# Two read groups and two gate groups moved from the heads stage into the split-product stage

**Trace summary.** The page is one execution under the profiler, slowest core; times in us unless marked ns, Lnnn a source line. Parts: engine busy times, 40 slices in busy tenths (PEclk is TensorE's granted clock), DMA queues, the critical chain, the costliest instruction groups (busy, mean ns, idle before and its releaser), DMA issues.

```text
span 4273.8 us, 73218 instructions
## 1 busy us (share of the span) xinstructions
PE 3931.7 (92%) x29090; PEld 3624.4 (85%) x29090; DVE 2727.3 (64%) x5274; ACT 1866.1 (44%) x3547; POOL 137.0 (3%) x148
## 2 busy tenths in 40 slices
PE   8778998899999999999978889888998998999998
PEld 7536777899999988988978888887766998999998
DVE  5655564577677765658667777776644757656654
ACT  4244433455445443535433443343423445544544
POOL 0000000000000000000011111210000000000000
PEclk9779999999999999999999999999999999999999
DMA  6673334477777867846722222223533645656653
GB/s 188 215 232 113 115 111 145 148 222 235 242 235 232 267 187 255 281 143 214 215 76 69 60 66 59 65 59 93 148 103 113 212 158 163 194 194 194 195 195 131
DMA packets 418321, 699.05 MB, mean 164 GB/s; under 512 B 47385, under 2 KB 115642, under 8 KB 417596
## 3 DMA queue, kind: packets, MB, share of 16 engines
q1 hardware_dynamic: 356928, 623.01, 46.8%
q10 hardware_dynamic: 61052, 71.37, 5.0%
HBM read 664.28 MB, written 29.36 MB: 162 GB/s over the span
## 4 chain that ended last, share of the span: by engine, by line
PE 51%; DVE 9%; ACT 2%; issue 1%; ACTq 1%; POOL 0%; DMA 0%; DVEq 0%; POOLq 0%
PE acc L635 11%; PE acc L636 10%; PE acc L637 10%; PE acc L677 4%; PE bank L2088 2%; PE bank L2079 2%; PE bank L2086 1%; PE bank L2578 1%; PE acc L1884 1%; PE bank L635 1%; PE bank L636 1%; PE bank L637 1%; DVE weights_lo L610 1%; DVE level_masks L1740 0%; DVE arena L1918 0%
## 5 line engine op out<-in xcount | busy, mean ns | idle before, releaser
L610 DVE TENSOR_TENSOR weights_lo<-weights_ring,weights_hi 128x512 fp32r<-128x512 f32 x1760 | 1206.8, 690 | 847.9 <-ACT weights_hi L595 844.7
L595 ACT ACTIVATE weights_hi<-weights_ring 128x512 fp32r<-128x512 f32 x1760 | 1103.5, 630 | 1225.2 <-PE acc L637 1074.9
L636 PE MATMUL acc<-arena_halves,weights_hi 128*128 128x256 f32 (+2 forms) x3648 | 1032.7, 283 | 0.0
L635 PE MATMUL acc<-arena_halves,weights_lo 128*128 128x256 f32 (+1 forms) x3456 | 980.1, 284 | 21.6 <-DVE weights_lo L610 21.6
L637 PE MATMUL acc<-arena_halves,weights_hi 128*128 128x256 f32 (+1 forms) x3456 | 976.5, 283 | 0.0
L636 PE MATMUL acc<-moving_halves,weights_hi 128*128 128x256 f32 x3008 | 840.2, 279 | 0.0
L635 PE MATMUL acc<-moving_halves,weights_lo 128*128 128x256 f32 (+1 forms) x2816 | 789.5, 280 | 43.1 <-DVE weights_lo L610 42.8
L637 PE MATMUL acc<-moving_halves,weights_hi 128*128 128x256 f32 (+1 forms) x2816 | 785.7, 279 | 0.0
L636 PEld LDWEIGHTS acc<-arena_halves,weights_hi 128*128 128x128 f32 x3648 | 690.0, 189 | 6.4 <-issue 0.5
L635 PEld LDWEIGHTS acc<-arena_halves,weights_lo 128*128 128x128 f32 x3456 | 655.3, 190 | 31.0 <-DVE weights_lo L610 13.4
L637 PEld LDWEIGHTS acc<-arena_halves,weights_hi 128*128 128x128 f32 x3456 | 653.3, 189 | 5.9
(11 more groups left out here) (497 smaller groups left out, 5371.7 us busy)
## 6 DMA issues: line engine op xcount, KB each, us to landing
weights_ring<-in_w_in SPq DMA_DIRECT2D x624, 256.0 KB, 3.0
weights_ring<-in_w_ff SPq DMA_DIRECT2D x512, 256.0 KB, 2.9
weights_ring<-in_w_ada SPq DMA_DIRECT2D x384, 256.0 KB, 3.6
weights_ring<-in_w_up SPq DMA_DIRECT2D x256, 256.0 KB, 3.0
weights_ring<-in_w_down SPq DMA_DIRECT2D x256, 256.0 KB, 3.7
weights_ring<-in_w_out SPq DMA_DIRECT2D x128, 256.0 KB, 3.0
weights_ring<-in_w_in SPq DMA_DIRECT2D x192, 128.0 KB, 2.2
weights_ring<-in_w_branch SPq DMA_DIRECT2D x96, 256.0 KB, 3.1
```

The source lines that it names most:

```text
L595: a.activation(whi, k.slot(g.ring[kc]), ACT.Copy).then_inc(*s.made("scalar_done", "high", n))
L610: v.tensor_tensor(wlo, k.slot(g.ring[kc]), whi.bitcast(F32), ALU.subtract).then_inc(*s.made("vector_done", "low", n))
L635: pe.matmul(g.out[m], wlo[:, cols], xhi, start=first, stop=False, skip_group_check=g.shared)
L636: pe.matmul(g.out[m], whi[:, cols], xlo, start=False, stop=False, skip_group_check=g.shared)
```

**Timings so far.**

- median of 3 runs: 4270.04 us (4264.26 to 4304.72)
- the profiled execution's own time: 4275.14 us
- its span in the profile: 4273.8 us
- TensorE (PE) busy: 3931.7 us, 92%
- TensorE weight loads (PEld) busy: 3624.4 us, 85%
- VectorE (DVE) busy: 2727.3 us, 64%
- ScalarE (ACT) busy: 1866.1 us, 44%
- GpSimd (POOL) busy: 137.0 us, 3%
- mean granted TensorE clock: 0.959

**Reference program.**

```python
def _token_mixers(u, lp, init_states, is_grid, with_output):
    parts = _split(u @ lp["w_in"], IN_SIZES)
    hg_ff, hg_fb, hg_i, dn_k, dn_v, dn_a, dn_b, hg_q, hg_g, dn_q, dn_z, hy_in, gate_in = parts
    hg_out, hg_states = _hgrn2(hg_q, hg_ff, hg_fb, hg_i, hg_g, ...)          # 8 heads, two directions
    dn_out, dn_states = _gated_deltanet(dn_q, dn_k, dn_v, dn_z, dn_a, dn_b, ...)   # 8 heads, two directions
    hy_out = _hyena(hy_in, ...)                                             # convolutions over the tokens
    branches = jnp.stack([hy_out, hg_out, dn_out], axis=2)
    proj = jnp.einsum('blgc,gcd->blgd', branches, lp["w_branch"])
    gate = jax.nn.sigmoid(gate_in.reshape(bsz, L, N_BRANCH, D_MODEL))
    y = jnp.sum(gate * proj, axis=2) @ lp["w_out"]
```

**Modification.** Read groups 11 and 12 and gate groups 0 and 1 become split groups and run in `project2` behind the other read groups. They alternate between the same two pairs of PSUM banks, and the 50 steps of the streams are handed out over 228 chunk steps in place of 164. The heads keep gate groups 2 to 5 as whole groups, in place of eight groups.

```diff
-READS = (4, 1, 0, 3, 2, 5, 6, 7, 8, 9, 10)
+READS = (4, 1, 0, 3, 2, 5, 6, 7, 8, 9, 10, 11, 12)
+BESIDE_STREAMS = [("read", n) for n in READS] + [("gates", n) for n in range(2)]
...
         for n in READS:
             read(n, **x2(T))
+        for n in range(2):
+            gates(n, **x2(T))
         whole = dict(whole=lambda kc: self.xin[:, kc, 0:T])
-        for n in range(11, 13):
-            read(n, **whole)
-        for n in range(6):
+        for n in range(2, 6):
             gates(n, **whole)
...
-            if g.name == "read" and g.split:
-                place = READS.index(g.index)
+            if (g.name, g.index) in BESIDE_STREAMS:
+                place = BESIDE_STREAMS.index((g.name, g.index))
                 banks = [0, 1] if place % 2 else [2, 3] if place else [4, 5]
...
 def project2_groups(k):
-    return k.some("w_in2a", *range(9)) + k.some("read", *READS)
+    return k.some("w_in2a", *range(9)) + beside_streams(k)
+
+def beside_streams(k):
+    return [k.groups[which] for which in BESIDE_STREAMS]
...
-        step = KD * READS.index(g.index) + kc
-        while self.given < (step + self.ahead - 5) * 50 / 164:
+        step = KD * BESIDE_STREAMS.index((g.name, g.index)) + kc
+        while self.given < (step + self.ahead - 5) * 50 / (KD * len(BESIDE_STREAMS) - 12):
             next(self.strand, None)
             self.given += 1
...
-    beside(lockstep(chains), 475, [(whole(k, g), 36) for g in k.some("read", 11, 12) + k.some("gates", *range(6))])
+    beside(lockstep(chains), 475, [(whole(k, g), 36) for g in k.some("gates", *range(2, 6))])
```

More of the change, by code:

```diff
@@ L1583, in project2_scalar @@
     split_scalar(k, project2_groups(k), {0: operand_scalar("w_in2", lambda kc: k.xin[:, kc, :]), 8: alpha_beta_scalar,
-                                         **{9 + i: beside_reads for i in range(len(READS))}})
+                                         **{9 + i: beside_reads for i in range(len(BESIDE_STREAMS))}})
     every(beside_reads.strand)
@@ L1611, in between @@
     def between(g, kc):
-        if g.index == READS[0] and kc == 1:
+        if (g.name, g.index) == BESIDE_STREAMS[0] and kc == 1:
             alpha_beta_columns(k)
@@ L1615, in project2_tensor @@
     split_tensor(k, project2_groups(k), {("w_in2a", 8, 10): lambda: alpha_beta_rows(k),
-                                         **{("read", g.index, kc): lambda g=g, kc=kc: between(g, kc)
-                                            for g in k.some("read", *READS) for kc in range(KD)}})
+                                         **{(g.name, g.index, kc): lambda g=g, kc=kc: between(g, kc)
+                                            for g in beside_streams(k) for kc in range(KD)}})
     every(beside_reads.strand)
@@ L1626, in project2_vector @@
     split_vector(k, project2_groups(k), {0: operand_vector("w_in2", lambda kc: k.xin[:, kc, :], make),
-                                         **{9 + i: beside_reads for i in range(len(READS))}}, k.columns_after)
+                                         **{9 + i: beside_reads for i in range(len(BESIDE_STREAMS))}}, k.columns_after)
     every(beside_reads.strand)
```

**Effect.** The kernel now needs 1.5% more time.

The changed kernel took 4354.9 us in the median of 4 runs (4313.74 to 4375.23) against 4270.26 us (4264.26 to 4304.72) for the kernel before. The medians lie 84.6 us apart; the ratio on record, 1.0146 with a 95% interval of 1.0096 to 1.0195, puts the slowdown at about 62 us, between 41 and 83 us.

The account below looks back on a forecast made before the run. The prediction took each head as bound by VectorE in one stretch and TensorE in the other, and the read stage as having some room: 4270 - 75 saved + 80 added = 4275 us, between 4232 and 4312 us.

Parts of the forecast that it names:

- Four split groups at undisturbed pace: Read stage: four added groups of 192 split products at 0.113 us each, 21.7 us a group, 87 us in all.
- the 7 us that a wider spread of the streams was to give back: Read stage: streams over 228 steps in place of 164 press VectorE less early, giving back 7 us, so 80 us added.
- VectorE bounds one part of a head: Heads: in one stretch VectorE is busy 48.15 of 50 us, TensorE 39.75, so removing filler there saves little.
- half of its 92 filler records: Heads, TensorE-bound stretch: removing 46 whole products at 0.22 us each saves 10 us a head, 81 us for eight.
- 6 us were allowed for waits and for the clock: Heads: waits for VectorE and ScalarE and a lower clock take back some of the saving, leaving 75 us saved.
- The chain of waits: Whole products hold 13.9% of 1300 us on the path, 181 us; removing half saves 90 us.
- a lower clock: Heads: where TensorE idles without filler its clock falls, taking back some of the saving; no separate size given.

Follow-up runs that it names:

- the repeat: The changed kernel with nothing altered, run and profiled a second time: 4346.72 us against 4295.6 us for the kernel before on the same chip, ratio 1.0121.
- the kernels with other heads: Changed kernel without filler in the heads (4271.62 us), or with spread short products (4304.42), products of constants (4361.67), short products before waits (4323.11).

**Why the prediction was wrong.**

The main cause of the slowdown: four split groups ahead of the heads cost 84.5 us (87.9 us in a second profile), and the heads that lost four whole groups gave back only 25.2 us (36.2 us). The forecast was 80 us added and 75 us saved, 4275 us in all, between 4232 and 4312. Filler means here the whole products that are handed out between the steps of the two chains of heads.

- *Four split groups at undisturbed pace (87 us), less 7 us, make 80 us.* Right in kind, 5 to 8 us short, or some 2 us more with the twelve products that passed the mark at which the stretch begins. The part that failed is the 7 us that a wider spread of the streams was to give back. TensorE's idle time in the read stretch was 310.1 - 272.5 = 37.6 us before and 394.6 - 355.8 = 38.8 us after, so nothing was given back: the same 50 steps of the streams make TensorE wait just as long when they lie further apart.
- *VectorE bounds one part of a head, and filler taken out there saves little.* Right. That part took 50.6 us a head with eight groups, 51.9 with four and 50.6 with none, with VectorE busy for 48.1 or 48.2 us of it each time.
- *In the other part TensorE is busy all the time, so half of its 92 filler records save 10 us a head, 81 us in all, of which 75 were kept.* This is the step that failed: 6 us were allowed for waits and for the clock, and 56 of the 81 us did not come (45 us in the second profile). That part became shorter by 4.4 us a head (50.6 to 46.2), or 35 us in all; 9 us of that were lost again in the VectorE part of this profile, 3 us in the repeat, where the TensorE part gave 41 us. Four heads gave 7.1 us each, at a clock of 1.00; the first gave 2.7 us, at 0.93; the second, fourth and sixth gave 1.3 us each (3.1 us in the repeat), at 0.89 to 0.97. Busy all the time with eight groups does not say that the chains could run that much faster without them: TensorE's idle time in that part rose from 0.9 to 3.9 us a head, as the chains' next products were not ready yet. The joining products of one chain waited 16.4 us over the heads for VectorE in place of 2.9, the level products of the other 17.9 us for ScalarE in place of 9.0. Two thirds of the idle time, and 13.5 of the 16.4 us, lie in the second, fourth and sixth head. With four groups over eight heads a gate group ends in every second head, and there its sigmoids come between the exponentials of the forget gate: ScalarE loads a table of 1.28 us each way, VectorE waits for ScalarE and TensorE for VectorE. With eight groups the sigmoids came behind these exponentials. This is read off the traces; no run moved the sigmoids alone. On the mean of a head, 4.4 us gained, 3.0 us more idle and 1.8 us of clock, which fell from 1.00 to 0.96 (0.04 of 46.2 us, an estimate), are 9.2 of the 10 us that were priced.
- *The chain of waits shows the same size, half of 181 us.* The whole products did leave the chain, 110 us of them (22.5% of 803 us before, 9.1% of 778 us after, over the heads). The heads were shorter by 25 us only, as other work moved onto the chain. A line's share of the path bounds what its removal can give; it is no estimate of it.
- *Some comes back as a lower clock.* It was named and is real as a record: the clock over the heads went from 0.96 to 0.90, and to 0.85 with no filler. But it lies for the most part in the stretches that VectorE holds anyway. With no filler and short products of constants in front of the idle waits, the clock rose from 0.85 to 0.93 and the heads took 743.4 us in place of 724.0. The Trainium skill, "TensorE: Matmul & The Clock Gate", section "What's actually happening", says that the default state is throttled and that activity releases the throttle. The traces agree, with 0.76 in the VectorE part without filler and 0.90 with the short products; that part did not become shorter by it, with 50.6 and 51.7 us. In the part that TensorE bounds a lower clock does cost time: the changed kernel's first head took 47.95 us there at 0.93, and heads with as many products took 43.2 to 43.9 us at 1.00.

With no filler at all the heads took 724.0 us, so taking out the remaining four groups as well freed 53.8 us, where taking out the first four freed 25.2 us; from the second profile of the changed kernel the two are 42.8 and 36.2 us. With 576 products of constants in place of the 512 of eight groups, with no loads and no stores, the heads were back at 808.1 us (803.1 with the eight groups). So the price of filler is mostly TensorE's time less what fits into waits. Why the first four taken out freed less than the last four is not settled: in the second profile the two differ by less than the 11 us by which the two executions do, and the sigmoids between the exponentials would work the same way, but no run isolates them.

The rest of the distance to the profiled 4359.9 us, 22.5 us behind the heads, is put down to pace and not to the change: the same instructions ran there at 851 products in 100 us and not 885. The two profiles of the changed kernel itself show both paces, at one granted clock, between 3350 and 3450 us. The slower pace between 3800 and 3900 us stands in the repeat and in one of the kernels with other heads, which ran on one chip, and not in the three others, which ran on another; the kernel before took 4295.6 us on the first of these chips (median of 9 runs) and 4264.61 us on the second (one run). So the chip may have a part in it. What is settled for the change is some 52 to 62 us, which by itself would put the kernel at 4322 to 4332 us, still above the range.

**What to carry to other kernels.**

Filler on an engine that shows 100% busy is worth its own time only down to the point at which the chain under it has to wait; cut a stage at the places where its bound changes, and look in each part at how long the other engines' results had been ready before the busy engine took them. Work that sits in such waits at 25 to 36 us for four groups should not move to a stage where the same four groups cost 84 to 88 us. When filler is thinned out, look also at where its last steps, here sigmoids with their table loads, come to lie in the chains. In these runs a low granted clock cost some 4 to 5 us a head in the part that TensorE bounds, and the part that VectorE bounds was as long at a mean clock of 0.76 as at 0.91.

**What the runs showed of the hardware.**

The split products of one stage ran at two paces, 885 and 851 products in 100 us (100 / 885 = 0.113 us and 100 / 851 = 0.118 us each), both at a granted clock of 1.00, so 4% apart with no mark in the clock. Between 3350 and 3450 us the two profiles of the changed kernel have 851 and 885, so the pace is not set by the program alone. The stages behind the heads took 1302.6 us in the profile of the kernel before, 1325.1 and 1322.6 us in two of the changed kernel, 1295.2 us in the kernel without filler, 1295.0 and 1299.0 us with short products at the filler steps and with products of constants in place of eight groups, and 1322.7 us with short products in front of the waits. The three times from 1295.0 to 1299.0 us come from one chip, and 1322.6 and 1322.7 us from another; whether the chip sets the pace was not tried. Within a profile it holds for hundreds of microseconds and changes at the gaps between stages: the kernel before has 852 products between 3300 and 3400 us and 885 between 3700 and 3800 us. In the slow stretch of the changed kernel ScalarE's copies each wait 0.78 us for the product that frees their buffer, in the fast stretch before the change 0.73 us, and in both VectorE's subtraction starts when the copy is done; the cause stays open.
